# Inverse softmax row sums: VectorE's reciprocal from the PSUM bank, in place of Ln and Exp on ScalarE

## What was changed

The two Ln and the Exp on ScalarE go. VectorE takes a reciprocal of each spread row sum from its bank at the place where `combine` follows (step 16 in place of 18), and TensorE's waits for the two ring banks are on VectorE's reciprocals.

```diff
@@ ring_free, in tensor_program
                 elif before[0] == "row":
-                    pe.wait_ge(*a_n.at(("ln",) + before[1:]))
+                    pe.wait_ge(*d_n.at(("inv",) + before[1:]))
@@ last_tile, in tensor_program
                     elif m_ == 5:
-                        pe.wait_ge(*a_n.at(("ln", 23, 0)))
+                        pe.wait_ge(*d_n.at(("inv", 23, 0)))
@@ scalar_program
-            def row_log(u, c):
-                ac.wait_ge(*pe_o.at(("row", u, c)))
-                if u:
-                    ac.wait_ge(*d_n.at(("o", u - 1)))
-                else:
-                    ac.wait_ge(*d_g.at(("q", 7)))
-                act(LA[:, c, :], ps[:, ring_bank["row", u, c], 0:NB], AF.Ln).then_inc(*a_n.mark(("ln", u, c)))
-
-            def row_inverse(u):
-                ac.wait_ge(*a_n.at(("ln", u, 1)))
-                act(LA, LA, AF.Exp, scale=-1.0).then_inc(*a_n.mark(("inv", u)))
...
-                    else:
-                        row_log(item[1], item[2])
...
-                if u >= 1 and hs == 16:
-                    row_inverse(u - 1)
...
-            row_log(23, 0)
-            row_log(23, 1)
-            row_inverse(23)
@@ vector_program
+            def row_inverse(u):
+                for c in range(2):
+                    ve.wait_ge(*pe_o.at(("row", u, c)))
+                    if u:
+                        ve.wait_ge(*d_n.at(("o", u - 1)))
+                    ve.reciprocal(out=LA[:, c, :], in_=ps[:, ring_bank["row", u, c], 0:NB]).then_inc(*d_n.mark(("inv", u, c)))
+
             def combine(u):
-                ve.wait_ge(*a_n.at(("inv", u)))
+                ve.wait_ge(*d_n.at(("inv", u, 1)))
...
-                if u >= 1 and hs == 18:
+                if u >= 1 and hs == 16:
+                    row_inverse(u - 1)
                     combine(u - 1)
...
+            row_inverse(23)
             combine(23)
```

## The program it belongs to

```python
def diff_attention(q, k, v, lam, lambda_init, g_subln):
    # q, k: (B, S, H, 2, 64); v: (B, S, H, 128); bidirectional
    ...
        s = jnp.einsum('bqhcd,bkhcd->bhcqk', qi, k).astype(jnp.float32) * scale
        pr = jax.nn.softmax(s, axis=-1)
        a = pr[:, :, 0] - lam * pr[:, :, 1]            # (B, H, Q, S)
        return jnp.einsum('bhqk,bkhd->bqhd', a.astype(v.dtype), v)
    ...
    o = rms_norm(o, g_subln) * (1.0 - lambda_init)     # per-head sub-layer norm
```

## Where the time went without the edit

| | |
|---|---|
| time, median of 3 | 1928.81 us |
| profiled execution | 1930.37 us, span of its slowest core 1928.8 us |
| spans of the eight cores | 1919.9 to 1928.8 us, granted TensorE clock 0.995 to 0.997 |
| TensorE matmul busy | 1868.1 us, 97% of the span |
| VectorE busy | 979.6 us, 51% |
| ScalarE busy | 770.9 us, 40% |
| chain that ended last | TensorE 95%, DMA 2%, VectorE 1%, issue 1% |

### Its profile

How to read it: one execution, slowest core, us unless ns; L and a number is a source line. 1 busy time by engine, 2 the same in 40 slices (tenths; PEclk the granted TensorE clock), 3 DMA queues, 4 the chain that set the end, 5 groups by cost and what they waited for, 6 DMA issues and landing times.

```text
span 1928.8 us, 34070 instructions; the slowest of 8 cores (1919.9 to 1928.8 us)
## 1 busy us (share of the span) xinstructions
PE 1868.1 (97%) x11850; PEld 1092.2 (57%) x11906; DVE 979.6 (51%) x1339; ACT 770.9 (40%) x1454; POOL 222.7 (12%) x326
## 2 busy tenths in 40 slices
PE   4999999998999999999999999999999999999996
PEld 1444455564556666666666545666644666644555
DVE  2654232244765555546666422666622466634568
ACT  4623201107999999853222100222200222233665
POOL 4510000000000000110000000000000000001232
PEclk9999999999999999999999999999999999999998
DMA  9772163282005455574444445444444464444613
GB/s 222 222 160 44 15 116 54 46 142 63 31 13 102 96 102 100 99 144 73 77 77 76 72 74 86 75 75 75 71 81 75 78 109 77 69 77 82 113 46 131
DMA packets 64034, 170.68 MB, mean 88 GB/s; under 512 B 10240, under 2 KB 24960, under 8 KB 63744
## 3 DMA queue, kind: packets, MB, share of 16 engines
q0 software_dynamic: 35136, 125.65, 39.6%
q1 hardware_dynamic: 27440, 41.55, 6.9%
q10 hardware_dynamic: 1296, 1.31, 0.2%
HBM read 279.42 MB, written 8.39 MB: 149 GB/s over the span
## 4 chain that ended last, share of the span: by engine, by line
PE 95%; DMA 2%; DVE 1%; issue 1%; ACT 0%; POOL 0%; SPq 0%; DVEq 0%; ACTq 0%; POOLq 0%
PE ps L400 95%; DMA big<-xo 1%; DVE big L1127 1%; ACT big L845 0%; DMA big<-big 0%; POOL big L1651 0%; DVE big L1130 0%; SPq L1760 0%; DVE big L1136 0%; SPq L1702 0%; ACT L845 0%; POOL big L1642 0%; DVEq L1818 0%; SPq L1695 0%; DVEq L1586 0%
## 5 line engine op out<-in xcount | busy, mean ns | idle before, releaser
L400 PE MATMUL ps<-big 128*128 128x342 bf16 (+4 forms) x11850 | 1868.1, 324 | 50.6 <-ACT big L845 15.0
L400 PEld LDWEIGHTS ps<-big 128*128 128x128 bf16 (+1 forms) x11906 | 1092.2, 98 | 825.9 <-issue 98.5
L845 ACT ACTIVATE big<-big 128x1024 f32<-128x1024 f32 (+11 forms) x550 | 414.2, 779 | 867.3 <-DVE big L1127 682.8
L1127 DVE TENSOR_TENSOR big<-big 128x342 f32<-128x342 f32 (+10 forms) x402 | 283.8, 717 | 167.5 <-ACT big L845 142.4
L1130 DVE SCALAR_TENSOR_TENSOR big<-big 128x1024 f32<-128x1024 f32 (+3 forms) x252 | 272.0, 1080 | 150.3 <-ACT big L845 137.8
L845 ACT ACTIVATE big<-ps 128x342 bf16<-128x342 f32 (+1 forms) x816 | 311.0, 517 | 66.8 <-PE ps L400 56.4
L1127 DVE TENSOR_TENSOR big<-ps,big 128x1026 f32<-128x1026 f32 (+6 forms) x247 | 202.2, 837 | 251.0 <-PE ps L400 241.9
L1127 DVE TENSOR_TENSOR big<-big,ps 128x342 f32<-128x342 f32 (+1 forms) x96 | 82.9, 866 | 272.7 <-PE ps L400 272.7
L845 ACT ACTIVATE big<-ps,big 128x512 bf16<-128x512 f32 (+1 forms) x74 | 47.3, 641 | 161.1 <-PE ps L400 161.1
L1642 POOL DMA_DIRECT2D big<-wup x88 | 46.5, 528 | 543.5 <-PE ps L400 509.3
L1642 POOL DMA_DIRECT2D big<-wo x48 | 25.4, 529 | 412.1 <-PE ps L400 396.5
(11 more groups left out here) (26 smaller groups left out, 74.5 us busy)
## 6 DMA issues: line engine op xcount, KB each, us to landing
big<-wup POOLq DMA_DIRECT2D x88, 512.0 KB, 5.1
big<-wo POOLq DMA_DIRECT2D x48, 512.0 KB, 6.4
big<-wdn POOLq DMA_DIRECT2D x32, 480.0 KB, 5.0
big<-xa SPq DMA_DIRECT2D x24, 512.0 KB, 5.0
big<-xo SPq DMA_DIRECT2D x16, 512.0 KB, 10.4
big<-wg POOLq DMA_DIRECT2D x16, 512.0 KB, 13.1
big<-wdn POOLq DMA_DIRECT2D x16, 448.0 KB, 4.7
y<-big SPq DMA_DIRECT2D x32, 192.0 KB, 2.0
```

The source lines that it names most:

```text
L400: return pe.matmul(out, lhsT=lhsT, rhs=rhs, start=start, stop=stop)
L845: return ac.activation(out=out, in_=in_, func=func, **kw)
L1127: return ve.tensor_tensor(out=out, in0=a, in1=b, op=op)
```

## A guess before measuring

The prediction took TensorE to bound late units and VectorE's added work to set early ones: 60 us of late TensorE idle time plus 18 us early, together 78 us, gave 2006 us, range 1958 to 2032 us.

## Timing with the edit

Run time went up by 5.6%.

The kernel became slower: 2036.79 us (median of 4 runs, 2036.18 to 2037.47) against 1928.55 us of the kernel before in the same comparison, a ratio of 1.056 (95% interval 1.0547 to 1.0573), 108 us more. The prediction was 2006 us, within 1958 to 2032 us: the direction was right, the size was 31 us short, and the time lies 5 us above the range. Times of kernels are medians of all their runs, some of which had a lower clock on one die; ratios and intervals compare the other runs alone, whose medians are at most 1.4 us lower.

A forecast was written before the change was run, and what follows sets the result against it.

The forecast's parts named there:

- Direction: Score steps 17 and 19 wait for a VectorE reciprocal each at two ring banks; slower, chance 0.80.
- The length of the pass: VectorE reciprocal from a bank: 8 x 342 x 1.02 ns plus 0.2 us fixed, 3.0 us each.
- The late units: Fifteen units with output-projection matmuls: of 6.0 us of reciprocals some 4.0 us become TensorE idle time, 60 us.
- The early units: First nine units: VectorE needs 16.3 us, more than 14.0 us; about 2.3 us per unit over eight, 18 us.
- The other side: Reciprocal at the rate of other passes: nothing stalls, ScalarE-bound early units lose up to 1.7 us each; about 1915 us; faster 0.16.

## Looking back

### Why the prediction was right in direction and wrong in size

**The main cause.** A VectorE reciprocal of 128x342 from a bank takes 2.26 us, against 0.51 us for a copy, and two of them, 4.4 us per unit, stand in VectorE's in-order queue ahead of results that TensorE waits for. The attention runs in 24 units: nine early ones, and fifteen late ones in which TensorE also does matmuls of the output projection. With copies in the place of the reciprocals and the same waits, the inversion left out, the kernel took 1942.5 us in place of 2036.8; with `combine` (VectorE's multiplication with the inverses) also back behind the add that ends a projection tile, 1931.5 us, against 1930.3 us of the kernel before. So 94 of the 108 us go with the length of the pass, and 11 of the remaining 14 us with the order that the change gave the queue.

**It is the queue, not the bank alone.** In the changed kernel TensorE does stop at the two ring banks that the reciprocals hold and that scores need. But freeing these banks early did not take the cost away: when they were released by copies and the reciprocals ran from SBUF, the kernel took 2076.8 us, slower still. The early units became shorter (18.1 us in place of 19.3), the late ones longer (23.9 in place of 20.5): TensorE then waited about 5 us per late unit for the add that frees the projection's bank, which stood behind the reciprocals, and its granted clock was 0.86 there. When the same reciprocals and `combine` stood two steps later, behind that add, it took 1979.8 us, at the same VectorE work and a clock of 1.00 in the late units. What costs is how much VectorE time lies ahead of the next thing that TensorE needs.

**Direction.** The prediction supposed that a reciprocal holds each element for several times as long as a copy, so that TensorE would wait at the two ring banks. This was right, and shown: 18.0 us of waits for reciprocals in seven late units, 23.9 us in seven early ones, where there was no such wait before.

**The length of the pass.** It was taken as 3.0 us, eight times the growth of other passes from a bank (1.02 ns per element) plus 0.2 us. It measured 2.26 us. With the fixed part of those other passes, 223 ns, that is (2264 - 223) ns over 342 elements or 6.0 ns per element, an estimate of 5.9 times as long. The Trainium skill, "VectorE: DVE Perf Modes", section "First, the fixed hardware budget", says that the reciprocal is an iterative divide with a repeat count of 8, and states no duration; to take that count as a factor on the time per element was the prediction's own step, which the measured 5.9 does not bear out. With the measured pass the prediction's own sum, late and early units together, gives about 44 us, 1973 us in all: the mechanism as it was stated accounts for less than half of the 108 us, and the pass that was taken too long hid part of what was missing.

**The late units: nearly right, by luck.** Forecast: 4.0 us more in each of fifteen, 60 us. Measured: 4.2 us, 64 us. The rule used, two passes less the 2.0 us that TensorE can still work, gives 2 x 2.26 - 2.0 = 2.5 us with the true length, and the trace has 2.6 us of waits for reciprocals. The 1.5 us that the long pass added by mistake were replaced by a term that was not seen: in the units at full clock 1.0 us for the projection's add, which the change put behind reciprocals and `combine` by moving `combine` from step 18 to step 16, and some 0.6 us of smaller losses. In the late units up to about 756 us of the profiled core no wait for the add shows; there the granted clock of about 0.92 stands in its place, at the same length of a unit.

**The early units: the step that failed.** Forecast: VectorE's busy time, 10.3 + 6.0 = 16.3 us, sets the unit, 18 us more in eight. Measured: about 5.4 us more per unit, 43 us in eight, with VectorE busy only 14.7 us of 18.6 to 19.9; 25 of the 31 us that the forecast was short lie here. The step took the unit as the busy time of its fullest engine. In fact the engines waited in turn, and the waits at the banks, counted in the late units only, add to the early ones too: 3.4 us per unit. The other 2 us are the clock, at which the forecast put nothing: in the unit below TensorE waits 2.27 and 0.99 us for the two reciprocals, with a few matmuls between, and the matmuls that follow run at a granted clock of 0.50, the lower level of 1.2 GHz, while TensorE is busy again. By stretch (us, then busy time of TensorE, weight load, VectorE, ScalarE and GpSimd, clock, DMA share, GB/s) in one early unit of the changed kernel:

```profile
533.92:541.00 7.08, 6.38 (x51) 3.37 (x50) 6.05 (x13) 6.29 (x18) 0.00 (x0) 1.00 0.00 1
541.00:543.00 2.00, 0.33 (x2) 0.29 (x3) 2.00 (x2) 0.00 (x0) 0.00 (x0) 0.96 0.00 0
543.00:549.00 6.00, 5.01 (x30) 2.01 (x29) 3.70 (x5) 2.73 (x6) 0.00 (x0) 0.50 0.01 3
549.00:553.78 4.78, 4.78 (x38) 2.99 (x40) 2.98 (x6) 4.45 (x13) 0.00 (x0) 0.93 0.01 2
```

TensorE works 0.33 us of the 2 us from 541 to 543, and the next 6 us run at 0.50. With the waits of seven early units filled with matmuls whose results are not used, the clock stayed at 1.00, these units fell from 19.3 to 17.3 us, and the kernel took 2023.7 us in place of 2036.8: 13 us of the 108 are the clock of these units. The Trainium skill, "TensorE: Matmul & The Clock Gate", section "Part 1: The HAM clock gate", says that the array is throttled by default and that activity releases it; the trace agrees, 0.50 behind the wait and 1.00 when it is filled.

**The other side.** The strongest way to a faster kernel was an inverse as quick as a copy, which would free the ScalarE-bound early units, 1915 us. It fell twice: the pass is not quick, and with copies in place of reciprocals the early units stayed at 13.9 us, against 13.8 before, although ScalarE had three passes less and was busy 35.6 of 40 us in place of 38.8. So ScalarE alone did not bound them. TensorE was busy 39.7 of the same 40 us before; with the copies it was busy 13.4 us of a unit and waited about 0.5 us more for a copy out of its bank. That leaves little to win, whatever ScalarE does, as long as TensorE's work stays the same.

**What stays open.** Some 0.6 us of each late unit were not traced to a cause, and the 2 us that the kernel with copies and `combine` behind the add was slower were not split into theirs; about 0.5 us of wait for a copy in each early unit is among them. What other orders or splits of the reciprocals would take was not tried.

### What to carry to other kernels

Before work moves to an engine with idle time, look at what stands behind it in that engine's queue and who waits for it: VectorE was busy half of the span, and yet two reciprocals and two copies more per unit cost 7.6 us in each late unit, or 1.2 us, according to whether an add that frees a bank stood behind or ahead of them; part of the 7.6 us was the lower clock that came with the longer wait. When a wait is removed, follow the queue to the next one before counting the gain. Where every engine waits in turn, a unit is the work and the waits along the chain, not the busy time of the fullest engine, and idle TensorE time can cost again through its clock.

### What the runs showed of the hardware

- VectorE's reciprocal of 128x342 f32 takes the same from PSUM (2264 ns) and from SBUF (2261 ns), 4.5 times a copy from the bank (506 ns).
- In early units of the changed kernel two waits of TensorE of about 2.3 and 1.0 to 1.4 us, a few matmuls apart, were followed by a granted clock of 0.50 for up to 6 us, in work that had run at 1.00; with 20 extra matmuls per unit in these waits it stayed at 1.00, and the kernel with more matmuls was 13 us faster.
